# Norm roots at the evictions, grouped-query units ahead of the latent heads, latent rotations on GpSimd

## What was changed

Four of the six input norms (0, 2, 3 and 5; those of the two feed-forward stages, 1 and 4, stay) transpose the raw rows `h`, and the root multiplies the rows of the product as they leave PSUM. In the first mixer the grouped-query query rows stay unscaled by their own norm; the root enters as the scale of the exponential and of the maximum. The first query tile is rotated before the sums of squares, which ScalarE now squares. The latent rows are rotated on GpSimd, ahead of its wait for the zeroed rows. The latent heads are transposed, one pair of heads at a time and queries and keys in turn, between the attention units 2 to 9, through one PSUM bank. The split of the first chunk of the output weights goes ahead of the evictions of the input product, and two further ones go into the attention, at steps 11 and 14.

```diff
-Z_BANKS = ((0, 384), (384, 768), (768, ZW))
+Z_BANKS = ((0, 512), (512, 768), (768, ZW))
+        SCALED = (1, 4)
+        SPLIT_AT = (11, 14)
@@ GpSimd
+            pool.wait_ge(tab_in, 16)
+            pool.wait_ge(qk_ok, 1)
+            pool.wait_ge(sq_ok, 1)
+            link(rotate(kro, zl[:, :, ZKR - ZCQ:], mlC, mlS, MR // 2, ka, kb))
+            pool.wait_ge(qk_tr, 3)
+            pool.tensor_copy(km[:, :, :, MN:], kro.unsqueeze(2).to_broadcast(hb)).then_inc(mrow_ok, 1)
+            pool.wait_ge(up_ok, T)
+            rotate(qm[:, :, :, MN:], qm[:, :, :, MN:], mlC.unsqueeze(2).to_broadcast(hb),
+                   mlS.unsqueeze(2).to_broadcast(hb), MR // 2, ma, mb).then_inc(mrow_ok, 1)
             pool.wait_ge(rows_zeroed, 16 * 3)
@@ ScalarE, pre(i)
+                if i in SCALED:
+                    for t in range(T):
+                        link(input_mean(i, t))
+                        inverse_root(rstd[:, t:t + 1], ss[:, t:t + 1], rstd_ok)
                 for q in range(4):
                     t, half = divmod(q, 2)
+                    if i not in SCALED and half == 0:
+                        last = input_mean(i, t)
                     act.wait_ge(xp_ok, 4 * i + q + 1)
                     upper(xTh[at], product(i, q), xh_ok)
+                if i not in SCALED:
...
+                    act.activation(rstd[:, :], ss[:, :], ACT.Ln, bias=eps[:, 0:1]).then_inc(rstd_log, 1)
...
+                    act.activation(rstd[:, :], rstd[:, :], ACT.Exp, scale=-0.5).then_inc(rstd_ready, 1)
@@ ScalarE, units and evictions
-                    s = GQA_SCALE if u < N_GQA else MLA_SCALE
+                        s = hq[:, 0, u, t:t + 1] if u < N_GQA else MLA_SCALE
-            ahead(C_UQ + 1)
+            ahead(C_UQ + 2)
-                copy(zqk[:, t, 0:384], zb[:, 0, 0:384])
-                copy(zqk[:, t, 384:ZV], zb[:, 1, 0:ZV - 384])
+                copy(zqk[:, t, 0:ZK], zb[:, 0, 0:ZK], r)
+                copy(zqk[:, t, ZK:ZV], zb[:, 1, 0:ZV - ZK], r).then_inc(z_ok, 1)
+            act.activation(sq, zqk, ACT.Square).then_inc(sq_ok, 1)
-            ahead(C_UQ + 2)
-            ahead(C_UKV + 2)
-            ahead(C_UKV + 3)
+            def heads_T(i):
+                if i in SPLIT_AT:
+                    ahead(C_UQ + 3 + SPLIT_AT.index(i))
+                b, kind = divmod(i - 2, 2)
+                if 0 <= b < 4 and kind == 0:
+                    act.wait_ge(mla_tr, 2 * b + 1)
+                    copy(qmT[0:MQ, 2 * b:2 * b + 2, :]..., ps[0:MQ, 7, :]).then_inc(mqT_ok, 1)
+            attention(0, N_U0, 2, heads_T)
@@ VectorE
-                for t in range(T):
-                    dve.wait_ge(rstd_ok, 2 * i + t + 1)
+                for t in range(T if i in SCALED else 0):
+                    dve.wait_ge(rstd_ok, 2 * SCALED.index(i) + t + 1)
                     dve.tensor_scalar(xn[:, t, :], h[:, t, :], rstd[:, t:t + 1], None, ALU.mult).then_inc(xn_ok, 1)
...
+            dve.wait_ge(z_ok, 1)
+            link(q_rows(0))
+            link(k_rows(0))
+            dve.wait_ge(sq_ok, 1)
...
+            dve.wait_ge(z_ok, 2)
+            link(k_rows(1))
+            dve.wait_ge(hrs_ok, 1)
...
+            dve.sem_inc(k_rows_ok, 1)
+            q_rows(1).then_inc(qk_ok, 1)
+            for k, factor in ((0, GQA_SCALE), (1, -GQA_SCALE)):
+                q = dve.tensor_scalar(hq[:, k, :, :], hrs[:, :, 0:NQ]..., factor, None, ALU.mult)
@@ TensorE, pre(i)
+                rows = xn if i in SCALED else h
...
+                    elif i == 0:
+                        pe.wait_ge(x_in[t], 16)
+                    else:
+                        pe.wait_ge(h_ok, 2 * (i - 1) + t + 1)
@@ TensorE, first mixer
+            def heads_T(i):
+                b, kind = divmod(i - 2, 2)
+                if i == 1:
+                    pe.wait_ge(up_ok, 2 * T)
+                if not 0 <= b < 4:
+                    return
+                if i == 2:
+                    pe.wait_ge(mrow_ok, 2)
+                if kind:
+                    pe.wait_ge(mqT_ok, b + 1)
+                else:
+                    at_least(pe, mkT_ok, b)
+                for hh in (0, 1):
+                    for t in range(T):
+                        q = pe.transpose(ps[0:MQ, 7, ...], (qm, km)[kind][:, t, 2 * b + hh, :], ident)
+                q.then_inc(mla_tr, 1)
+            attention(0, N_U0, heads_T)
```

More of the change, by code:

```diff
@@ L116, in hybrid_encoder @@
         hrs = sb("hrs", [P, T, 12])
+        hq = sb("hq", [P, 2, NQ, T])
         smax = sb("smax", [P, 3, T])
@@ L167, in hybrid_encoder @@
         grow = carve(2 * HD).rearrange("p (i n) -> p i n", i=2)
+        sq = xf[:, 0:T * ZV].rearrange("p (t n) -> p t n", t=T)
         kmT = arena[:, 0:MH * SEQ].rearrange("p (h n) -> p h n", h=MH)
@@ L241, in hybrid_encoder @@
         rstd_ok = sem("rstd_ok")
+        ss_ok = sem("ss_ok")
+        rstd_log = sem("rstd_log")
+        rstd_ready = sem("rstd_ready")
         xn_ok = sem("xn_ok")
@@ L264, in hybrid_encoder @@
         qkT_ok = sem("qkT_ok")
+        kT_ok = sem("kT_ok")
         mrow_ok = sem("mrow_ok")
+        rope_step = sem("rope_step")
+        sq_ok = sem("sq_ok")
+        hq_ok = sem("hq_ok")
+        k_rows_ok = sem("k_rows_ok")
         mla_tr = sem("mla_tr")
@@ L446, in hidden_used, with unscaled @@
             used(eng, expert_chunk(e) - 1 if c < 2 else expert_chunk(e) + FFN_AT["d", c - 2, 1])
+        def unscaled(i):
+            return (0, 0, 1, 2, 0, 3)[i]
         def of(x, n):
@@ L517, in _, with link, rotate @@
             pool.dma_start(y_tiles[:, 0, NE - 1, :], blank).then_inc(rows_zeroed, 16)
+            steps = [0]
+            def link(ins):
+                steps[0] += 1
+                ins.then_inc(rope_step, 1)
+                pool.wait_ge(rope_step, steps[0])
+            def rotate(out, rows_, cos, sin, half, a, b):
+                pool.tensor_tensor(a, rows_, cos, ALU.mult)
+                lo, hi = slice(0, half), slice(half, 2 * half)
+                pool.tensor_tensor(b[..., lo], rows_[..., hi], sin[..., lo], ALU.mult)
+                link(pool.tensor_tensor(b[..., hi], rows_[..., lo], sin[..., hi], ALU.mult))
+                return pool.tensor_tensor(out, a, b, ALU.add)
+            mlC = table("mlC").rearrange("p (t n) -> p t n", t=T)
+            mlS = table("mlS").rearrange("p (t n) -> p t n", t=T)
+            spare = zqk.rearrange("p t n -> p (t n)")
+            hb = [P, T, MH, MR]
+            ma, mb = (spare[:, i * 512:(i + 1) * 512].rearrange("p (t h n) -> p t h n", t=T, h=MH) for i in range(2))
+            ka, kb, kro = (spare[:, 1024 + i * 64:1024 + (i + 1) * 64].rearrange("p (t n) -> p t n", t=T) for i in range(3))
+            pool.wait_ge(tab_in, 16)
[7 more added lines that the diff above has]
+                   mlS.unsqueeze(2).to_broadcast(hb), MR // 2, ma, mb).then_inc(mrow_ok, 1)
             pool.wait_ge(rows_zeroed, 16 * 3)
@@ L577, in upper, with input_mean @@
                 copy(out, in_).then_inc(ok, 1)
-            def pre(i):
-                for t in range(T):
[L581 to L586, removed]
+            def input_mean(i, t):
+                if i == 0:
+                    act.wait_ge(x_in[t], 16)
+                else:
+                    act.wait_ge(h_ok, 2 * (i - 1) + t + 1)
+                return mean_square(xn[:, t, :], h[:, t, :], ss[:, t:t + 1])
+            def pre(i):
+                if i in SCALED:
+                    for t in range(T):
+                        link(input_mean(i, t))
+                        inverse_root(rstd[:, t:t + 1], ss[:, t:t + 1], rstd_ok)
                 for q in range(4):
                     t, half = divmod(q, 2)
+                    if i not in SCALED and half == 0:
+                        last = input_mean(i, t)
                     act.wait_ge(xp_ok, 4 * i + q + 1)
@@ L591, in pre, with row_scale @@
                     upper(xTh[at], product(i, q), xh_ok)
+                if i not in SCALED:
+                    last.then_inc(ss_ok, 1)
+                    act.wait_ge(ss_ok, unscaled(i) + 1)
+                    act.activation(rstd[:, :], ss[:, :], ACT.Ln, bias=eps[:, 0:1]).then_inc(rstd_log, 1)
+                    act.wait_ge(rstd_log, unscaled(i) + 1)
+                    act.activation(rstd[:, :], rstd[:, :], ACT.Exp, scale=-0.5).then_inc(rstd_ready, 1)
+            def row_scale(i, t):
+                act.wait_ge(rstd_ready, unscaled(i) + 1)
+                return rstd[:, t:t + 1]
             def post(j, y):
@@ L618, in prT, with attention @@
                 copy(prT_buf, bank(T_BANK[u % 2])).then_inc(prT_ok, 1)
-            def attention(first, n, per):
+            def attention(first, n, per, beside=lambda i: None):
                 for i in range(n + 4):
@@ L625, in attention @@
                         exps(first + i)
+                    beside(i)
                     if i >= 4 and (i - 4) % per == per - 1:
@@ L634, in ple @@
                     gates_ready(act, l, t)
```

(147 more changed lines are left out.)

## The computation

```python
def rms_norm(x, g):
    xf = x.astype(jnp.float32)
    y = xf * lax.rsqrt(jnp.mean(xf * xf, axis=-1, keepdims=True) + NORM_EPS)
    return (y * g.astype(jnp.float32)).astype(x.dtype)

def mixer_gqa_mla(a, ...):
    zin = a @ w_in
    q_a, k_a, v_a, c_q, c_kv, k_r = jnp.split(zin, AB_SPLITS, axis=-1)
    q_a = axial_rotary(rms_norm(q_a, gqa_qn), row_cs, col_cs)      # 8 heads of 64
    k_a = axial_rotary(rms_norm(k_a, gqa_kn), row_cs, col_cs)      # 2 heads of 64
    o_a = dense_blocked_attention(q_a, k_a, v_a, HEAD_DIM ** -0.5)
    q_m = rms_norm(c_q, mla_qn) @ w_uq                             # 8 heads of 64 + 32
    q_m = [q_m[..., :64], apply_rotary(q_m[..., 64:], *mla_cs)]
    kv = rms_norm(c_kv, mla_kvn) @ w_ukv                           # 8 heads of 64 + 64
    k_m = [kv[..., :64], apply_rotary(k_r, *mla_cs) for every head]
    o_m = dense_blocked_attention(q_m, k_m, kv[..., 64:], 96 ** -0.5)
    return jnp.concatenate([o_a, o_m], axis=-1) @ w_out

for i in range(2):
    h = h + rms_norm(mixer(rms_norm(h, mix_pre_g[i])), mix_post_g[i])
    h = h + rms_norm(ffn(rms_norm(h, ffn_pre_g[i])), ffn_post_g[i])      # layer 1: top 2 of 8 experts
    gate = jax.nn.sigmoid(rms_norm(h, ple_gate_norm_g[i]) @ ple_w_gate[i])
    h = h + rms_norm((p[i] @ ple_w_proj[i]) * gate, ple_post_g[i])
```

## Where the time went without the edit

| what | value |
|---|---|
| time, median of 3 runs | 1803.37 us (1799.4 to 1811.47) |
| time of the profiled execution | 1810.05 us |
| its span | 1808.2 us |
| TensorE matmul busy | 1710.1 us (95%) |
| VectorE busy | 1237.0 us (68%) |
| ScalarE busy | 1040.4 us (58%) |
| GpSimd busy | 30.7 us (2%) |
| chain that ended last | PE 88%, DVE 6%, ACT 3%, DMA 2%, issue 2% |
| mean DMA rate | 258 GB/s |

### Profiler output for the unedited kernel

The page is one execution under the profiler, slowest core; times in us unless marked ns, Lnnn a source line. Parts: engine busy times, 40 slices in busy tenths (PEclk is TensorE's granted clock), DMA queues, the critical chain, the costliest instruction groups (busy, mean ns, idle before and its releaser), DMA issues.

```text
span 1808.2 us, 21461 instructions
## 1 busy us (share of the span) xinstructions
PE 1710.1 (95%) x8903; PEld 1440.7 (80%) x8903; DVE 1237.0 (68%) x1008; ACT 1040.4 (58%) x934; POOL 30.7 (2%) x39
## 2 busy tenths in 40 slices
PE   7698999997999789999999999999999999999996
PEld 6467999986887678878778999997888888887865
DVE  4755544456555488888888645445888888888884
ACT  4454444345444367777777543434777777776763
POOL 1000000000000010000000000000000000002000
PEclk9698999998999899999999999999999999999998
DMA  8703555553552179999999855556999999999960
GB/s 273 291 27 131 187 187 186 187 184 119 187 186 81 46 295 368 354 368 377 344 387 371 306 187 183 183 183 214 357 365 361 386 366 370 377 335 397 373 230 24
DMA packets 190484, 467.16 MB, mean 258 GB/s; under 512 B 7566, under 2 KB 7616, under 8 KB 190368
## 3 DMA queue, kind: packets, MB, share of 16 engines
q1 hardware_dynamic: 183472, 440.62, 68.5%
q0 software_dynamic: 5680, 20.75, 3.1%
q10 hardware_dynamic: 1216, 4.21, 0.6%
HBM read 449.82 MB, written 15.73 MB: 257 GB/s over the span
## 4 chain that ended last, share of the span: by engine, by line
PE 88%; DVE 6%; ACT 3%; DMA 2%; issue 2%; ACTq 0%; SPq 0%; DVEq 0%
PE ps L1299 27%; PE ps L1300 27%; PE ps L1301 27%; PE ps L1285 4%; DVE wlo L384 1%; PE ps L1582 1%; ACT whi L377 1%; PE ps L1357 1%; DMA raw<-in_moe_w_gate 1%; DVE xn L884 1%; DVE h L886 1%; DMA raw<-in_moe_w_down 1%; DVE xTl L852 1%; DVE arena L871 0%; PE ps L1567 0%
## 5 line engine op out<-in xcount | busy, mean ns | idle before, releaser
L384 DVE TENSOR_TENSOR wlo<-raw,whi 128x2048 fp32r<-128x2048 f32 (+1 forms) x422 | 955.4, 2270 | 415.2 <-ACT whi L377 413.9
L377 ACT ACTIVATE whi<-raw 128x2048 fp32r<-128x2048 f32 (+1 forms) x422 | 798.9, 1898 | 424.3 <-PE ps L1301 391.5
L1299 PE MATMUL ps<-wlo,fr_arena 128*128 128x512 f32 (+1 forms) x1428 | 571.8, 400 | 14.2 <-DVE fr_arena L852 11.9
L1300 PE MATMUL ps<-whi,fr_arena 128*128 128x512 f32 (+1 forms) x1428 | 565.8, 396 | 0.0
L1301 PE MATMUL ps<-whi,fr_arena 128*128 128x512 f32 (+1 forms) x1428 | 565.5, 396 | 0.0
L1299 PEld LDWEIGHTS ps<-wlo,fr_arena 128*128 128x128 f32 x1428 | 269.4, 189 | 79.8 <-DVE wlo L384 7.6
L1301 PEld LDWEIGHTS ps<-whi,fr_arena 128*128 128x128 f32 x1428 | 269.7, 189 | 65.1
L1300 PEld LDWEIGHTS ps<-whi,fr_arena 128*128 128x128 f32 x1428 | 269.7, 189 | 61.0
L1299 PE MATMUL ps<-xTl,whi 128*128 128x256 f32 x896 | 254.3, 284 | 2.4 <-DVE xTl L852 2.4
L1300 PE MATMUL ps<-xTh,whi 128*128 128x256 f32 x896 | 254.1, 284 | 0.0
L1301 PE MATMUL ps<-xTh,wlo 128*128 128x256 f32 x896 | 254.1, 284 | 0.0
(11 more groups left out here) (179 smaller groups left out, 877.7 us busy)
## 6 DMA issues: line engine op xcount, KB each, us to landing
raw<-in_moe_w_gate SPq DMA_DIRECT2D x112, 1024.0 KB, 5.7
raw<-in_moe_w_up SPq DMA_DIRECT2D x112, 1024.0 KB, 6.3
raw<-in_moe_w_down SPq DMA_DIRECT2D x112, 1024.0 KB, 5.8
raw<-in_dil_w_qkv SPq DMA_DIRECT2D x18, 1024.0 KB, 5.2
raw<-in_ffn_w_gate SPq DMA_DIRECT2D x14, 1024.0 KB, 5.1
raw<-in_ffn_w_up SPq DMA_DIRECT2D x14, 1024.0 KB, 5.1
raw<-in_ffn_w_down SPq DMA_DIRECT2D x14, 1024.0 KB, 4.9
raw<-in_ple_w_gate SPq DMA_DIRECT2D x8, 1024.0 KB, 4.9
```

Of the source, the lines that this page charges most:

```text
L377: act.activation(whi[:, n % SPLIT, 0:w], raw[:, n % RAW, 0:w], ACT.Copy).then_inc(whi_ok, 1)
L384: dve.tensor_tensor(wlo[:, n % SPLIT, 0:w], raw[:, n % RAW, 0:w], whi[:, n % SPLIT, 0:w].bitcast(F32), ALU.subtract).then_inc(split_ok, 1)
L1299: pe.matmul(out_, lh, rl, start=start, stop=False, skip_group_check=True)
L1300: pe.matmul(out_, lh, rh, start=False, stop=False, skip_group_check=True)
```

## Timing with the edit

Change in run time: -1.5%.

The changed kernel took 1777.41 us (median of four runs, 1773.78 to 1778.4), the kernel before 1804.8 us (1799.4 to 1811.47, four runs). The ratio is 0.9846, with a 95% interval of 0.9813 to 0.988: faster by 1.5%, or about 27.4 us. I had said 1787 us and 1779 to 1797 us.

What follows compares the result with a forecast made beforehand. The prediction took a chain through VectorE, not TensorE, to bound the stretch before the first scores. About 11 us there (19 - 6.8 - 1.5) plus 5 us in the norms made 16 us: 1787 us, range 1779 to 1797 us.

Steps and rivals of the forecast that it cites:

- The expert stage is untouched.: Expert stage: the forecast expected no change there and gave it no term in the 16 us sum.
- The sum for the intended work: Whole kernel: about 11 us net in the first mixer plus 5 us in four input norms, 16 us.
- First scores 19 us earlier, at about 61 us: First mixer: with splits, latent rotations, scaling and transposes out of VectorE's stretch, scores start at about 61, not 79.90 us.
- 6.8 us for the 32 transposes between attention units: First mixer's attention: 32 moved transposes of about 0.21 us each add 6.8 us where TensorE is already full.
- 1.5 us for GpSimd and the two weight splits in the attention: First mixer: allowance of 1.5 us lost to GpSimd's rotation arriving late and two splits inside the attention.
- A net gain of 11 us in the first mixer: First mixer: 19 us earlier scores, less 6.8 us of transposes and 1.5 us allowance, gives about 11 us.
- 5 us for the norms, 1.5 us for each of three and 0.5 us for the first: Four input norms: transposes no longer wait for root and scaled rows, saving 5 us in all.
- The way to the other side: First mixer: slow GpSimd holds TensorE at the third unit over 30 us, about 1825 us; slower by over 1%: 0.04.

## Looking back

### Why the prediction was wrong

**Main cause of the measured outcome.** The change removed 27.4 us (1804.8 to 1777.41 us), and two things did so. About 16 us came from the work that the change rearranges: with everything of the change in place, but its new tile `hq` of 128 bytes allocated last, the kernel took 1789.32 us against 1804.4 us (ratio 0.9912). About 12 us came from where the new tile pushed `fr_arena`, a large tile behind it that holds the stationary operand of most products of 512 columns: 128 unused bytes ahead of this tile, in the otherwise unchanged kernel before, took it to 1789.92 us (ratio 0.9926). The matmuls then start every 0.2290 us instead of every 0.2333 us. On 4284 such matmuls that would be 18 us, an estimate; by the ratios the runs gave 12 to 14 us, and the rest is not explained.

**The step that failed: "The expert stage is untouched."** No instruction of it was changed, and it still became 14.2 us shorter in the trace (984.5 to 970.3 us). The sum had no term for the addresses of the tiles behind a new one, and gave no reason for putting it at nothing. The line of the diff that mattered, `hq = sb("hq", ...)`, stood ahead of two large tiles, and the costliest groups of the profile before read from one of them. The sum for the intended work was 16 us, and the kernel with the new tile last measured 1804.4 times 0.0088, 15.9 us. The predicted time of 1787 us and its range, 1779 to 1797 us, were built of those terms alone; the range held 1789.32 us but not 1777.41 us. That the sum for the intended work came out is in part luck, as the steps below show.

**First scores 19 us earlier, at about 61 us: right.** They came 20.1 us earlier, at 59.79 us.

**6.8 us for the 32 transposes between attention units: too large.** They took 5.0 us. The price of 0.21 us each was read where the granted clock was 0.54 (20 rows in 4.27 us from 72.98 us on in the kernel before); in the attention they took 0.16 us each.

**1.5 us for GpSimd and the two weight splits in the attention: far too small.** TensorE's idle time in the attention grew by 6.0 us (10.54 us of 60.6 against 4.53 us of 48), and 1.6 us more went to the same matmuls at a lower granted clock (0.89 against 0.93). The splits are on the chain there for 8.2 us: a split of ScalarE and then VectorE takes 4.1 us, one unit takes about 2.5 us, and the stretch around the two splits holds 6.2 us of idle time where the kernel before has none. GpSimd cost 0.7 us of waiting, at another place. No kernel was run with the splits elsewhere, so their part is read from the trace and not shown by a run.

**A net gain of 11 us in the first mixer: about right, by errors that cancel.** By the traces 20.1 us won, less 5.0, 6.0 and 1.6 us, leave 7.5 us at the start of the output product. The output product then ran at a granted clock of 1.00 instead of 0.93, in 22.0 instead of 23.6 us, for which I had no term: 9.1 us in all. By runs, the changed kernel with the norms' scaling put back ahead of the transposes took 1783.08 us (ratio 0.9876); with the tile's 12 us taken off its gain, about 10 us remain for the mixer's new order.

**5 us for the norms, 1.5 us for each of three and 0.5 us for the first: the sum about right, its parts not.** Putting the scaled rows back cost 5.4 us, with intervals that overlap. By the traces the fourth and the sixth norm gained 2.5 us each, and the third 0.2 us: there TensorE was still in the embedding's product when the last residual row was ready, so leaving out the scaling let it start hardly earlier. It has to be asked of each norm what TensorE does when the residual rows are ready.

**The way to the other side, a GpSimd that is much slower, or slows VectorE, and holds TensorE: its mechanism came, its size did not.** I had priced all the latent rotations with their copy at twice VectorE's 3.3 us; GpSimd took 6.0 us (57.72 to 63.75 us), and TensorE waited for it 0.7 us and not over 30. It did slow VectorE: two small products of two operands took 0.67 and 0.70 us beside it instead of 0.16 us, about 1.0 us together. The time given for this case does not follow from its terms either: 30 us on top of 1787 us is 1817 us and not 1825.

### What to carry to other kernels

A new tile is a change to every tile allocated behind it. Before a gain or a loss is put down to the instructions of a diff, allocate the new tile last, or put unused space of its size into the old kernel, and look at the start-to-start time of the costliest matmuls: here 4 ns of 233, on 4284 matmuls, were worth about 12 us, and the whole rearrangement 16 us. When a piece of work is moved into a stage that TensorE fills, compare its longest single piece with the length of one unit; here, with splits of 4.1 us among units of 2.5 us, the idle time of TensorE grew by 6.0 us, almost a third of the 20.1 us that the earlier start had won. And take the price of a matmul from a row at the clock that it will run at: 0.21 us at a granted clock of 0.54 became 0.16 us.

### What the runs showed of the hardware

The pace of a matmul with 512 columns of 4-byte data depends on where its stationary operand starts in a partition. Where `fr_arena` starts 64 bytes past a multiple of 256, the matmuls start 0.2290 to 0.2291 us apart (the kernel after, the kernel before with 128 unused bytes ahead of both large tiles or of `fr_arena` alone, and the kernel after with the norms scaled ahead). Where it starts 192 bytes past one (the kernel before, the kernel after with the new tile last, and the kernel before with 256 unused bytes) or on one (64 unused bytes), they start 0.2329 to 0.2333 us apart. All eight kernels fall into these two groups, whatever else they do, and at the same granted clock of 1.00 in the expert stage. So does the length of that stage: 970.3 to 974.8 us in the first group, 984.0 to 988.4 us in the second. That the remainder by 256 is what counts rests on one pair, 211392 and 211648, which are alike; in the better group `fr_arena` always starts at 211520.

`fr_arena` itself was not tried at 128 bytes past a multiple of 256, but another stationary operand lies there in all eight kernels: `xTh` and `xTl`, at 139392 and 147584. Their matmuls of 512 columns at full clock start 0.227 us apart in every one of the traces (400 to 640 us), as here in the kernel before, in the product behind the fourth norm, where six steps take 1.36 us:

```profile
452.83 0.39 PE L1299 MATMUL ps<-wlo,xTh 128*128 128x512 f32 x1
453.05 0.39 PE L1300 MATMUL ps<-whi,xTh 128*128 128x512 f32 x1
...
454.19 0.39 PE L1299 MATMUL ps<-wlo,xTh 128*128 128x512 f32 x1
```

That is another tile in another stage, so it does not show that `fr_arena` would gain there; a kernel with 192 unused bytes ahead of it would. Whether it is the load of the stationary operand itself, or its place against that of the moving operand (`whi` and `wlo`, which did not move), was not tried either: a single load takes 189 ns in both groups, and the mechanism stays open.

The Trainium skill, in "SBUF — State Buffer", section "Operand start alignment", has an operand start at any multiple of its element size, 4 bytes for fp32. All four places of `fr_arena` here keep that rule; what they cost differs all the same, by ratios of 0.9926 against 1.0005. In "TensorE: Matmul & The Clock Gate", section "Wait — 56ns, not 53.3ns?", matmuls of 512 columns back to back are 215.7 ns apart when warm. Here, with a weight load for each, even the better place of `fr_arena` gives 229 ns, and the worse 233 ns.
